# Order of the mixer stages in a hybrid decoder layer: convolution chunks between the RG-LRU groups, RNN projection first

### Which function is being tuned?

```python
z = x @ w_in                               # split: a_val, a_gate, b_x, b_gate, g_a, g_b
u  = a_val * sigmoid(a_gate)
ca = silu(layer_norm(causal_dwconv([ctx_a, u], w_dw_a)))    # 31 taps, conformer branch
y_a = ca @ w_proj_a
cb = causal_dwconv([ctx_b, b_x], w_dw_b)                    # 4 taps, RNN branch
hs, h_last = rg_lru(cb, h0, ...)           # r, i gates (16 heads of 80), h = a*h + sqrt(1-a^2)*i*cb
y_b = (hs * gelu(b_gate)) @ w_proj_b
mix = (sigmoid(g_a) * y_a + sigmoid(g_b) * y_b) @ w_out
x1 = layer_norm(ALPHA * x + mix)
ff = square(relu(x1 @ w_ff1)) @ w_ff2
y  = layer_norm(ALPHA * x1 + ff + sigmoid(x1 @ w_ple_gate) * (p @ w_ple_proj))
```

### Which lines change?

A new order of the mixer's stages.

All ten input groups of the RNN branch now run first. The eight convolution chunks are emitted as fillers between the first and the second part of the RNN groups: 2, 2 and 1 in the first half, 1, 1 and 1 in the second. The LayerNorm statistics come after both halves. The RNN projection runs before the conformer projection, keeps its result in a new buffer `m_b` that lies over the inputs of the two convolutions, and each of its eight chunks is followed by one application of the LayerNorm. The order of the weight loads follows.

```diff
+            pl.append(("pb", i, wsrc(w_pb, 10, 512 * i, 512), 10, 512))
+            pl.append(("in_gb", i, wsrc(w_in, 8, 5632 + 512 * i, 512), 8, 512))
+        for i in range(2):
             pl.append(("pa", i, wsrc(w_pa, 8, 512 * i, 512), 8, 512))
             pl.append(("in_ga", i, wsrc(w_in, 8, 4608 + 512 * i, 512), 8, 512))
-        for i in range(2):
-            pl.append(("pb", i, wsrc(w_pb, 10, 512 * i, 512), 10, 512))
-            pl.append(("in_gb", i, wsrc(w_in, 8, 5632 + 512 * i, 512), 8, 512))
...
+        _off_u = arena.off
         uA = arena.alloc(8, 544, BF16)
         bxb = arena.alloc(10, 516 if prompt else 112, BF16)
+        _save = arena.off
+        arena.reset(_off_u)
+        m_b = arena.alloc(8, N, F32)
...
-        def rg_half(h, norm_chunks):
-            norm_chunks = list(norm_chunks)
-            for grp in ((0, 1), (2, 3), (4,)):
-                sts = [rg_stage1(h, m) for m in grp]
-                for st in sts:
-                    rg_stage2(st)
-                for _ in grp:
-                    if norm_chunks:
-                        lna_norm(norm_chunks.pop(0))
-            for c in norm_chunks:
-                lna_norm(c)
-
-        nxt = 0
-        for i in range(8):
-            ng = 2 if i < 2 else 1
-            for _ in range(ng):
-                s2_group(nxt)
-                nxt += 1
-            conva_chunk(i)
+        for c in range(10):
+            s2_group(c)
...
+        ca_next = [0]
+
+        def filler(n):
+            for _ in range(n):
+                if ca_next[0] < 8:
+                    conva_chunk(ca_next[0])
+                    ca_next[0] += 1
+
+        def rg_half(h, fill):
+            for grp, nf in zip(((0, 1), (2, 3), (4,)), fill):
+                sts = [rg_stage1(h, m) for m in grp]
+                filler(nf)
+                for st in sts:
+                    rg_stage2(st)
+
         convb_half(0)
+        rg_half(0, (2, 2, 1))
+        convb_half(1)
+        rg_half(1, (1, 1, 1))
+        filler(8)
...
         lna_stats()
-        rg_half(0, range(0, 4))
-        convb_half(1)
-        rg_half(1, range(4, 8))
...
+        for i in range(2):
+            (wpb, rpb, _, _), (wgb, rgb, _, _) = w_take("pb", i, 2)
+            for m in range(4):
...
+                DVE(stt(m_b.t[:, c, 0:N], t1[:, 0:N], 1.0, by[:, 0:N], ALU.add, ALU.mult), [rt1, rby], [m_b.res[c]])
+                lna_norm(c)
         for i in range(2):
             (wpa, rpa, _, _), (wga, rga, _, _) = w_take("pa", i, 2)
...
-                DVE(stt(m_a.t[:, c, 0:N], t1[:, 0:N], 1.0, by[:, 0:N], ALU.add, ALU.mult), [rt1, rby], [m_a.res[c]])
...
                 DVE(stt(t1[:, 0:N], t1[:, 0:N], 1.0, by[:, 0:N], ALU.add, ALU.mult), [rt1, rby], [rt1])
-                DVE(tt(mixin.t[:, c, 0:N], t1[:, 0:N], m_a.t[:, c, 0:N], ALU.add), [rt1, m_a.res[c]], [mixin.res[c]])
+                DVE(tt(mixin.t[:, c, 0:N], t1[:, 0:N], m_b.t[:, c, 0:N], ALU.add), [rt1, m_b.res[c]], [mixin.res[c]])
```

More of the change, by code:

```diff
@@ L480, in emit_tile @@
         xT = arena.alloc(8, N, BF16)
+        _off_u = arena.off
         uA = arena.alloc(8, 544, BF16)
         bxb = arena.alloc(10, 516 if prompt else 112, BF16)
+        _save = arena.off
+        arena.reset(_off_u)
+        m_b = arena.alloc(8, N, F32)
+        assert arena.off <= _save
+        arena.reset(_save)
         assert (not prompt) or arena.off - offAB <= 40 * N * 2 + 64, (arena.off, offAB)
@@ L755, in rg_stage2 @@
                 dbg_dump1("hh", c, hh[:, 0:N], rhh)
-        def rg_half(h, norm_chunks):
-            norm_chunks = list(norm_chunks)
-            for grp in ((0, 1), (2, 3), (4,)):
-                sts = [rg_stage1(h, m) for m in grp]
-                for st in sts:
-                    rg_stage2(st)
-                for _ in grp:
-                    if norm_chunks:
-                        lna_norm(norm_chunks.pop(0))
-            for c in norm_chunks:
-                lna_norm(c)
-        nxt = 0
-        for i in range(8):
-            ng = 2 if i < 2 else 1
-            for _ in range(ng):
-                s2_group(nxt)
-                nxt += 1
-            conva_chunk(i)
+        for c in range(10):
+            s2_group(c)
         if prompt and not last:
-            DVE(lambda e: e.tensor_copy(out=ucar[:, :, :], in_=uA.t[:, :, NT:NT + 30]), flat(uA.res), [r_ucar])
             DVE(lambda e: e.tensor_copy(out=bcar[:, :, 0:3], in_=bxb.t[:, :, NT:NT + 3]), flat(bxb.res), [r_bcar])
@@ L780, in emit_tile @@
             return
-        convb_half(0)
-        lna_stats()
-        rg_half(0, range(0, 4))
-        convb_half(1)
-        rg_half(1, range(4, 8))
[L786 to L789, removed]
+        ca_next = [0]
[10 more added lines that the diff above has]
+                    rg_stage2(st)
+        convb_half(0)
+        rg_half(0, (2, 2, 1))
+        convb_half(1)
+        rg_half(1, (1, 1, 1))
+        filler(8)
+        if prompt and not last:
+            DVE(lambda e: e.tensor_copy(out=ucar[:, :, :], in_=uA.t[:, :, NT:NT + 30]), flat(uA.res), [r_ucar])
+        lna_stats()
         if STOP == 'S4':
             return
-        m_a = convo
+        for i in range(2):
+            (wpb, rpb, _, _), (wgb, rgb, _, _) = w_take("pb", i, 2)
+            for m in range(4):
+                c = 4 * i + m
+                by, rby = bank()
+                for kc in range(10):
+                    PE(mm(by[:, 0:N], wpb[:, kc, m * 128:(m + 1) * 128], hg2.t[:, kc, 0:N], kc == 0, kc == 9),
+                       [rpb, hg2.res[kc]], [rby], signal=(kc == 9))
+                bg, rbg = bank()
+                for kc in range(8):
+                    PE(mm(bg[:, 0:N], wgb[:, kc, m * 128:(m + 1) * 128], xT.t[:, kc, 0:N], kc == 0, kc == 7),
+                       [rgb, xT.res[kc]], [rbg], signal=(kc == 7))
+                t1, rt1 = tmp()
+                ACT(act(t1[:, 0:N], bg[:, 0:N], AF.Tanh, scale=0.5), [rbg], [rt1])
+                DVE(stt(m_b.t[:, c, 0:N], t1[:, 0:N], 1.0, by[:, 0:N], ALU.add, ALU.mult), [rt1, rby], [m_b.res[c]])
+                lna_norm(c)
         for i in range(2):
@@ L807, in emit_tile @@
                 ACT(act(t1[:, 0:N], bg[:, 0:N], AF.Tanh, scale=0.5), [rbg], [rt1])
-                DVE(stt(m_a.t[:, c, 0:N], t1[:, 0:N], 1.0, by[:, 0:N], ALU.add, ALU.mult), [rt1, rby], [m_a.res[c]])
[L809 to L822, removed]
                 DVE(stt(t1[:, 0:N], t1[:, 0:N], 1.0, by[:, 0:N], ALU.add, ALU.mult), [rt1, rby], [rt1])
-                DVE(tt(mixin.t[:, c, 0:N], t1[:, 0:N], m_a.t[:, c, 0:N], ALU.add), [rt1, m_a.res[c]], [mixin.res[c]])
+                DVE(tt(mixin.t[:, c, 0:N], t1[:, 0:N], m_b.t[:, c, 0:N], ALU.add), [rt1, m_b.res[c]], [mixin.res[c]])
         if DEBUG and first:
+            dbg_dump("u2", uA, 8, 30, "bf16")
+            dbg_dump("convo", convo, 8, 0, "f32")
+            dbg_dump("ca2", ca2, 8, 0, "bf16")
             dbg_dump("hg2", hg2, 10, 0, "bf16")
```

### What did one profiled run look like?

The page is one execution under the profiler, slowest core; times in us unless marked ns, Lnnn a source line. Parts: engine busy times, 40 slices in busy tenths (PEclk is TensorE's granted clock), DMA queues, the critical chain, the costliest instruction groups (busy, mean ns, idle before and its releaser), DMA issues.

```text
span 2444.2 us, 24681 instructions; the slowest of 8 cores (2399.3 to 2444.2 us)
## 1 busy us (share of the span) xinstructions
PE 1653.8 (68%) x8045; PEld 768.0 (31%) x8045; DVE 734.9 (30%) x1110; ACT 701.9 (29%) x1286; POOL 581.1 (24%) x544
## 2 busy tenths in 40 slices
PE   5973588978935989879359798793587972422224
PEld 2431233433412434434124343341233431322121
DVE  1545441220065422300663323106624310031001
ACT  2144324111354241112551421125524302151210
POOL 1023322140044131400441414104414122021111
PEclk9987799998967999989679999896798985555557
DMA  9722588899305978993059699830494994939598
GB/s 156 182 49 46 90 126 119 129 163 173 95 12 84 154 101 133 159 181 105 2 85 165 90 134 160 184 111 1 68 150 88 141 154 96 215 57 130 95 152 135
DMA packets 210291, 285.14 MB, mean 117 GB/s; under 512 B 4876, under 2 KB 194006, under 8 KB 210007
## 3 DMA queue, kind: packets, MB, share of 16 engines
q0 software_dynamic: 197584, 214.28, 59.8%
q1 hardware_dynamic: 12583, 69.30, 8.3%
HBM read 478.99 MB, written 20.53 MB: 204 GB/s over the span
## 4 chain that ended last, share of the span: by engine, by line
PE 42%; DMA 25%; POOL 9%; DVE 8%; ACT 7%; issue 7%; DVEq 0%; POOLq 0%; ACTq 0%; SPq 0%
PE pp L337 41%; DMA wslot<-w_in 10%; DMA wslot<-w_ff 9%; ACT tmp L322 4%; POOL arena L325 3%; POOL tmp L325 3%; ACT L322 2%; DMA wslot<-w_pp 2%; DVE tmp L325 2%; DVE tmp L328 1%; PE pp L340 1%; DVE arena L328 1%; POOL tmp L328 1%; DMA dslot<-dA 1%; ACT arena L322 1%
## 5 line engine op out<-in xcount | busy, mean ns | idle before, releaser
L337 PE MATMUL pp<-arena,wslot 128*128 128x512 bf16 (+1 forms) x4340 | 876.1, 367 | 491.7 <-DVE arena L334 123.4
L337 PEld LDWEIGHTS pp<-arena,wslot 128*128 128x128 bf16 x4340 | 395.1, 107 | 964.2 <-issue 602.6
L337 PE MATMUL pp<-wslot,arena 128*128 128x512 bf16 (+1 forms) x1700 | 393.6, 393 | 39.6 <-DMA wslot<-w_ff 27.8
L322 ACT ACTIVATE tmp<-pp 128x512 f32<-128x512 f32 (+1 forms) x330 | 171.4, 520 | 576.6 <-PE pp L337 568.7
L337 PE MATMUL pp<-arena,dslot 128*128 128x512 bf16 (+1 forms) x1440 | 276.0, 353 | 64.2 <-DVE dslot L325 31.9
L337 PEld LDWEIGHTS pp<-wslot,arena 128*128 128x128 bf16 (+1 forms) x1700 | 171.3, 102 | 256.8 <-issue 74.5
L322 ACT ACTIVATE arena<-pp 128x512 bf16<-128x512 bf16 (+11 forms) x236 | 94.2, 418 | 469.1 <-PE pp L340 318.3
L322 ACT ACTIVATE arena<-pp,colv_t 128x128 bf16<-128x128 f32 (+3 forms) x226 | 111.5, 515 | 383.2 <-PE pp L337 246.3
L337 PEld LDWEIGHTS pp<-arena,dslot 128*128 128x128 bf16 x1440 | 127.9, 104 | 207.5 <-issue 74.2
L325 DVE TENSOR_TENSOR arena<-tmp 128x512 bf16<-128x512 f32 (+1 forms) x130 | 91.1, 700 | 283.0 <-ACT tmp L322 282.8
L325 POOL TENSOR_TENSOR arena<-arena,bc_t 128x1024 f32<-128x1024 f32 (+1 forms) x68 | 162.7, 2393 | 30.2 <-DVE arena L328 15.4
(11 more groups left out here) (80 smaller groups left out, 1074.9 us busy)
## 6 DMA issues: line engine op xcount, KB each, us to landing
wslot<-w_ff POOLq DMA_DIRECT2D x80, 1024.0 KB, 17.8
wslot<-w_in POOLq DMA_DIRECT2D x40, 1024.0 KB, 17.3
dslot<-dA SPq DMA_DIRECT2D x32, 992.0 KB, 6.6
wslot<-w_in POOLq DMA_DIRECT2D x20, 1280.0 KB, 16.8
wslot<-w_pb POOLq DMA_DIRECT2D x10, 1280.0 KB, 13.9
wslot<-w_pa POOLq DMA_DIRECT2D x10, 1024.0 KB, 10.0
wslot<-w_out POOLq DMA_DIRECT2D x10, 1024.0 KB, 13.2
wslot<-w_pg POOLq DMA_DIRECT2D x10, 1024.0 KB, 17.6
```

Source lines behind the costliest of these rows:

```text
L322: return lambda e: e.activation(out=out, in_=in_, func=func, scale=scale, bias=bias)
L337: return lambda e: e.matmul(out, lhsT=lhsT, rhs=rhs, start=start, stop=stop)
```

### What were the times without the change?

| | before |
|---|---|
| time, median of 3 runs (range) | 2441.47 us (2439.46 to 2445.08) |
| the profiled execution: time / span of its slowest core | 2445.83 us / 2444.2 us |
| spans of the 8 cores | 2399.3 to 2444.2 us |
| busy share of the span: TensorE, DVE, ACT, POOL | 68%, 30%, 29%, 24% |
| mean granted TensorE clock, slowest core | 0.828 |

### What happened to the run time?

Change in run time: -3.6%.

| | before | after |
|---|---|---|
| time, median of 10 runs | 2447.83 us | 2361.66 us |
| ratio, 95% interval | | 0.9641 [0.9621, 0.9661] |
| profiled execution: time / span of its slowest core | 2445.83 / 2444.2 us | 2356.62 / 2354.8 us |
| spans of the 8 cores | 2399.3 to 2444.2 us | 2307.2 to 2354.8 us |
| granted TensorE clock, mean of core 7 | 0.828 | 0.843 |

The kernel is faster by 3.6%, some 88 us.

What follows compares the result with a forecast made beforehand. TensorE was to bound the merged stretch of a full tile, about 96 us instead of 161. Savings of 3 x 40 + 20 = 140 us gave 2302 us, range 2245 to 2375.

Steps and rivals of the forecast that it cites:

- The main cause: Full prompt tile: eight convolution chunks, 55 us, move into TensorE's waits under the scans; TensorE then bounds, about 96 us, not 161.
- The LayerNorm out of the scans' chains: Scan stretch of a full tile: eight applications, 34 us of POOL work, leave the chains, which shrink from 106 to about 72 us.
- 40 us for a full tile: Each full prompt tile: 65 us saved, less 8, 8 and 9 us given back, leaves 40 us; counted three times.
- the later weights: After the input groups, now without convolution between them: second weight and gate weights come later than needed, costing 8 us.
- thin filling at the ends of the halves: Ends of the two scan halves in a full tile: thinly filled with convolution work, costing 9 us.
- The tail: Conformer projection of a full tile: waits some 8 us for the last LayerNorm chunk after the RNN projection.
- 20 us gained in the first tile: First tile: diagonals built on DVE collide with the scans, so half a full tile's gain was counted, 20 us.
- Nothing for the sample tile: Sample tile: bound by transfers, so no gain was counted.
- The way to a slower kernel: Convolution evacuations ahead of ACT's square roots hold up scans, no overlap, 10 us tail a tile: about 2480 us; slower: 0.04.

### Why the forecast of 140 us came out as 88

The forecast was faster, 2302 us with a range up to 2375; the kernel took 2361.66 us against 2447.83. The direction and the main mechanism held: three full tiles gained 110 us together and the sample tile 24. The term that failed is the first tile's, which lost 46 us instead of gaining 20.

- **The main cause: the convolution fills TensorE's waits under the scans (right).** The prediction said that in a full tile TensorE is saturated in the convolution and starved in the scans, so that moving 55 us of convolution matmuls between the scans saves most of them. With the convolution put back ahead of the scans in all tiles, and all else kept, tiles 2 to 4 took 483.5, 482.0 and 493.5 us against 451.8, 449.8 and 462.1 with it: 31 to 32 us a tile come from the interleaving, with the rest of the change in place. TensorE's work came out as forecast: from the first short convolution to the statistics it was busy for 99 us (core 7, third tile), and the prediction said at most 96. The Trainium skill's page "Perfetto Trace Analysis", section "Optimization Strategy", says that interleaving stretches whose most contended engines differ may pay; the trace agrees, with 113.8 us of TensorE work in 134 us where the scans alone had 40.8 in 106.
- **The LayerNorm out of the scans' chains (right in direction, too large, and little gain by itself).** The prediction took all 34 us of POOL's work out of the chains, from 106 to about 72 us. With the convolution put back ahead of the scans in all tiles, the time from the first projection of the scans to the last scan result fell from 116.3 to 95.2 us: 21 us, not 34. The conformer projection then waited 12 us for the last LayerNorm chunk, and the full tiles kept 2 to 8 us; the kernel took 2422.1 us, ratio 0.99. With the interleaving kept but the conformer projection first again, TensorE waited 41.7 us for the LayerNorm instead of 12, and the full tiles kept 1 to 6 us; that kernel took 2524.03 us, ratio 1.0224, because its first tile lost 83 us. So neither half earned more than 8 us in a full tile, and both together 35 to 39: the interleaving needs the late statistics, and the applications behind these need the RNN projection to cover them.
- **40 us for a full tile (near, with errors that cancel).** Measured were 35.9, 34.6 and 39.3 us. On core 7 the later weights, put at 8 us, cost nothing: the wait ahead of the input groups stayed 16.6 us (16.4 before) and no other above 0.4 us came up. In place of 9 us for thin filling at the ends of the halves there were 20 us of waits, and elsewhere: 12 of them while ACT and POOL evacuate the short convolutions, and 5.7 for a result that the waiting matmuls do not read (dependencies are tracked in blocks of 2048 bytes; with the scan results on a block of their own this wait was gone). The tail, put at 8 us, was 10.7. That the sum fits is in part luck.
- **20 us gained in the first tile (wrong, the step that failed).** It lost 46 us (494.2 to 540.1), 66 us off the forecast, more than the whole miss of 52. I saw that DVE builds the diagonals there and would collide with the scans, but counted half of a full tile's gain for it, without following the queues. It is a matter of order. A build stood in DVE's queue behind the group's gate work, the convolution behind the build, the square roots in ACT's queue behind the convolution's evacuation, and the next group behind the scans, so the stretch ran in series and TensorE waited 88.7 us for builds of 4.28 us. With the builds emitted ahead of the gate work, with nothing else changed, the waits for them fell to 44.9 us, the first tile took 494.0 us and the kernel 2316.75; with the first tile's convolution ahead of its scans, as before, 488.1 us and 2305.92.
- **Nothing for the sample tile (wrong).** It gained 23.9 us. With the convolution back ahead of the scans it took 435.4 us, as long as before (435.8), so the interleaving earned this too. On core 7 TensorE had waited 22.0 us there for loads of the stored diagonals, and 24.2 with the convolution put back; in the changed kernel no such wait is left. Other waits moved too (for scan results from 12.9 to 48.8 us, for the LayerNorm's last step from 36.6 to 4.6), so how the 23.9 us are made up is open.
- **The way to a slower kernel (half right).** The fear was that the convolution's evacuations ahead of the square roots in ACT's order would undo the overlap. They did form a link of the first tile's chain, but with that order kept and the builds moved the loss was gone.

The terms add up: 140 forecast, less 66 for the first tile, less 10 for the three full tiles, plus 24 for the sample tile, makes 88.

### What carries over to other kernels?

Put the work of a saturated stretch into the waits of a starved one, and then follow what the moved work needs: here a late LayerNorm that wanted cover of its own, without which some 30 us a full tile were given back. When work moves between others on an in-order queue, price its place and not its length: the eight builds of 4.28 us cost the first tile 46 us more behind the gate work than ahead of it. Look at the exceptional tile (the first, the last, the small one) by itself, and read a wait's releaser against the dataflow: a wait for something that the instruction does not read is a matter of tracking granularity, and here one line that starts a buffer on its own block took the changed kernel from some 2358 to 2298 us.

### What did the runs show of the hardware?

- The same POOL operation had different durations in different stretches. The subtraction of the mean (two 128x512 f32 inputs) took 1822 ns on average in the scans, with DVE busy 68 of 106 us, and 1281 ns under the projections, with DVE busy 30 of 75 us. The Trainium skill's page "SBUF — State Buffer", section "SBUF: two separate sides", says that a GpSimd operation that reads SBUF and a DVE operation with two SBUF inputs exclude each other at a shared port pair; the rows do not decide it. The multiplication that follows, also with two such inputs, went the other way, from 1397 to 1464 ns, while the last operation, with one large input, fell from 1068 to 767 ns; no run here isolates the cause.
- The matmuls after a wait ran slower than those without one. In the changed kernel the 26 after the 5.67 us wait took 8.04 us at a granted clock of 0.71; with the padded buffer, where that wait is gone, 28 took 6.20 us at the same place at 1.00 (full speed, 2.4 GHz). The two stretches of core 7, columns as in the stage tables, the clock third from the end:

```profile
1126.62:1134.50 7.88, 7.88 (x27) 3.17 (x28) 4.29 (x7) 4.18 (x6) 1.04 (x1) 0.71 0.00 1
1110.69:1116.70 6.01, 6.01 (x29) 2.74 (x28) 2.66 (x5) 5.63 (x7) 0.00 (x0) 1.00 0.49 169
```

  The clock of the whole merged stretch was 0.91 with the wait and 0.96 without. From the first short convolution to the RNN projection the third tile of core 7 took 133.3 us with the wait (1090.43 to 1223.69) and 123.4 without (1081.58 to 1205.01): removing 5.67 us of waiting returned 9.8 us there. In the mean over the cores, tiles 2 to 4 as a whole became 6.3, 8.9 and 4.9 us shorter.
